# Values, modulation blocks and first scores placed inside the query/key head pipeline of a two-layer backbone

## What was changed

The twelve value groups become steps of the head pipeline (nine to twenty-three); their evictions, before on ScalarE and VectorE in turns, go to VectorE; the staging of the context values moves from `scr` to `maskt`, and the ring of exponentials begins with the part over the rotation tables. Four modulation blocks (4 to 7 of layer 0) are spread over the pipeline, at steps 7, 11, 15 and 19, and their matmuls go between those of `s0` and of the value groups. The loads of later blocks are let go at step 6 instead of 19. The attention's first six score steps follow pipeline steps 26 to 31. The attention still carries six modulation blocks, the MLP of layer 0 now eight. In the seam norms all multiplications by the statistic go to VectorE, and seven of eight modulations to ScalarE (before: four each on VectorE and ScalarE).

```diff
@@ tile_norm
-                    tt(tmr[:, u, :], xT[:, t, kc, cs], rsr[:, ru, cs], ALU.mult, [b_xT[kc][t], b_rs[ru]], [b_tm[u]], eng=("pool" if kc % 2 else "dve"))
+                    tt(tmr[:, u, :], xT[:, t, kc, cs], rsr[:, ru, cs], ALU.mult, [b_xT[kc][t], b_rs[ru]], [b_tm[u]])
-                    if kc % 2:
+                    if kc != 3:
@@ attn_alloc
-        A["P_ring"] = Ring(range(12)); ...
-        A["main_ring"] = Ring([0, 1, 2, 3]); A["aux_ring"] = Ring([4, 5, 6, 7])
+        A["P_ring"] = Ring(list(range(4, 12)) + list(range(4))); ...
+        A["main_ring"] = Ring([0, 1, 2, 3]); A["aux_ring"] = Ring([4, 5, 6])
@@ qk_items, s0
                     for kc in range(8):
                         mm(ps[:, bk, :], sv[:, kc, oc * 128:(oc + 1) * 128], hT[:, kc, sl], kc == 0, kc == 7,
                            [blk.buf, b_hT[kc][t]], [b_ps[bk]], inc=(kc == 7))
+                        if tiny_q and kc < 7:
+                            tiny_q.pop(0)()
@@
-    def v_proj(blk):
...
+    def v_group(blk, tc):
+        def f():
+            ensure(blk)
+            sv = v8(wsl[:, blk.slot, :])
+            nvst = maskt[:].rearrange("p a n -> p (a n)")[:, 0:1024].rearrange("p (j c) -> p j c", j=4)
             t = tc // 4
-            bk = bank_ring.next()
+            bk = A["aux_ring"].next()
             for kc in range(8):
                 mm(ps[:, bk, 0:256], hT[:, kc, tc * 128:(tc + 1) * 128], sv[:, kc, 256:512], kc == 0, kc == 7,
                    [blk.buf, b_hT[kc][t]], [b_ps[bk]], inc=(kc == 7))
+                if tiny_q and kc < 7:
+                    tiny_q.pop(0)()
             if tc < 8:
...
+                cp("dve", A["V"][:, 4 + tc, :, 0:128], ps[:, bk, 0:256].rearrange("p (h n) -> p h n", h=2), [b_ps[bk]], [A["b_V"][1 + t]])
+                return
+            cp("dve", nvst[:, tc - 8, :], ps[:, bk, 0:256], [b_ps[bk]], [b_early[0], b_early[1]])
+            cp("act", A["V"][:, 4 + tc, :, 0:128], nvst[:, tc - 8, :].rearrange("p (h n) -> p h n", h=2), [b_early[0], b_early[1]], [A["b_V"][3]])
+            if tc == 11:
+                S.dma("sp", o_nv.rearrange("(j p) c -> p j c", p=128), nvst, reads=[b_early[0], b_early[1]], chan=A["b_scr"][2])
+        return f
@@ build, the pipeline
-    NX[19] = [attn_hold_off]
-    for s_, cur in enumerate(pipeline_steps([it[:5] for it in qitems], [0, 1, 2, 3, 4])):
+    def rebank():
+        A["main_ring"].items = [4, 5, 6]
+        A["aux_ring"].items = [7]
+        drain()
+    att, att_last = attention_steps()
+    exq = [mod_blk(0, hb, spread=True) for hb in range(4, 4 + 4)]
+    NX.setdefault(6, []).append(attn_hold_off)
+    for i, s_ in enumerate((9, 10, 11, 12, 14, 15, 16, 18, 20, 21, 22, 23)):
+        NX.setdefault(s_, []).append(v_group(bkv, i))
+    for i, e_ in enumerate(exq):
+        NX.setdefault((7, 11, 15, 19)[i], []).extend([drain, e_])
+    NX.setdefault(23, []).append(rebank)
+    NX.setdefault(24, []).append(lambda: release(bq0))
+    NX.setdefault(25, []).extend(att[0:2])
+    NX.setdefault(28, []).append(lambda: release(bq1))
+    NX.setdefault(30, []).append(lambda: release(bkv))
+    for i in range(6):
+        NX.setdefault(26 + i, []).append(att[2 + i])
+    for s_, cur in enumerate(pipeline_steps([(it[0], it[1], it[2], it[4], it[3]) for it in qitems], [0, 1, 2, 4, 3])):
         steps.extend(cur)
         if s_ in NX:
             steps.extend(NX[s_])
-    steps.append(lambda: v_proj(bkv))
-    steps.append(lambda: (release(bq0), release(bq1), release(bkv)))
-    att, att_last = attention_steps()
-    ex0 = [mod_blk(0, hb, spread=True) for hb in range(4, 10)]
+    att = att[8:]
+    ex0 = [mod_blk(0, hb, spread=True) for hb in range(8, 12)] + [mod_blk(1, hb, spread=True) for hb in range(2)]
@@ build, the MLP of layer 0
-    extras0 = [[(0, 10)], [(0, 11)]] + [[(1, 2 * i), (1, 2 * i + 1), rp[i]] for i in range(5)] + [[lambda: ret_rcs()]]
+    rest = [(1, hb) for hb in range(2, 10)]
+    extras0 = [[rest.pop(0)], [rest.pop(0)]]
+    for i in range(5):
+        k_ = len(rest) // (5 - i)
+        extras0.append(rest[:k_] + [rp[i]])
+        del rest[:k_]
+    extras0.append([lambda: ret_rcs()])
```

More of the change, by code:

```diff
@@ L605, in attn_alloc @@
         A["b_cvb"] = S.dma_buf("cvb")
-        A["P_ring"] = Ring(range(12)); A["qn_ring"] = Ring(range(4)); A["t1_ring"] = Ring([(tmr[:, 0, :], b_tm[0]), (tmr[:, 1, :], b_tm[1]), (A["t1c"], Buf("t1c"))])
-        A["main_ring"] = Ring([0, 1, 2, 3]); A["aux_ring"] = Ring([4, 5, 6, 7])
+        A["P_ring"] = Ring(list(range(4, 12)) + list(range(4))); A["qn_ring"] = Ring(range(4)); A["t1_ring"] = Ring([(tmr[:, 0, :], b_tm[0]), (tmr[:, 1, :], b_tm[1]), (A["t1c"], Buf("t1c"))])
+        A["main_ring"] = Ring([0, 1, 2, 3]); A["aux_ring"] = Ring([4, 5, 6])
         A["ntm_ring"] = Ring([(A["scr"][:, i * 512:(i + 1) * 512], A["b_ntm"][i]) for i in range(2)]
```

## The program it belongs to

```python
def adaln_params(cond, w, b):
    m = (jax.nn.silu(cond) @ w + b)[:, None, :]
    return jnp.split(m, 6, axis=-1)

def attn_qkv(h, w_qkv, q_norm, k_norm, use_rope):
    qkv = h @ w_qkv
    ...
    q = rms_norm(q, q_norm)
    k = rms_norm(k, k_norm)
    if use_rope:
        q = axial_rope(q)
        k = axial_rope(k)
    return q, k, v
...
for i in range(DEPTH):
    mc = adaln_params(c_ctx[None, :], w_mod[i], b_mod[i])
    ms = adaln_params(c, w_mod[i], b_mod[i])
    hp = modulate(rms_norm(xp, norm_g[i, 0]), mc[0], mc[1])
    hs = modulate(rms_norm(xs, norm_g[i, 0]), ms[0], ms[1])
    ...  # attention (i = 0; its new k and v are outputs) or retention (i = 1)
    xp = xp + mc[2] * op
    xs = xs + ms[2] * os_
    hp = modulate(rms_norm(xp, norm_g[i, 1]), mc[3], mc[4])
    hs = modulate(rms_norm(xs, norm_g[i, 1]), ms[3], ms[4])
    xp = xp + mc[5] * sq_relu_mlp(hp, mlp_w1[i], mlp_w2[i])
    xs = xs + ms[5] * sq_relu_mlp(hs, mlp_w1[i], mlp_w2[i])
```

## Baseline

| what | before |
|---|---|
| time, median of 3 runs | 1368.98 us |
| time of the profiled execution | 1368.96 us |
| its span (slowest core, core 6) | 1367.4 us |
| busy: PE | 1225.5 us (90%) |
| busy: VectorE (DVE) | 761.2 us (56%) |
| busy: ScalarE (ACT) | 538.6 us (39%) |
| busy: GpSimd (POOL) | 205.1 us (15%) |
| chain that ended last, PE's share | 75% |
| chain that ended last: VectorE, DMA, ScalarE | 8%, 6%, 4% |
| load of a modulation block, issue to landing | 9.8 us median, 24 blocks |
| matmuls of the modulation blocks, busy | 100.7 us, 768 matmuls |

### One profiled run, no edit

One profiled execution on the slowest core, in us unless ns is written; L12 is line 12 of the kernel. 1 busy time (PEld: TensorE's weight loads), 2 busy tenths in 40 slices (PEclk: granted clock), 3 DMA queues, 4 the chain that ended last, 5 costly groups with the idle time before them and its releaser, 6 DMA issues.

```text
span 1367.4 us, 21936 instructions; the slowest of 8 cores (1354.9 to 1367.4 us)
## 1 busy us (share of the span) xinstructions
PE 1225.5 (90%) x7437; PEld 643.9 (47%) x7570; DVE 761.2 (56%) x1246; ACT 538.6 (39%) x804; POOL 205.1 (15%) x284
## 2 busy tenths in 40 slices
PE   1577889899999999997989999898999999999995
PEld 0233467654444444443455655565444444444443
DVE  3277223337566556664575646474674566655555
ACT  1388679846311221112464545453552211122132
POOL 3145000003100000000133232322230000000000
PEclk8789899999999999998999999999999999999997
DMA  9902623501651356455211312223236133133013
GB/s 170 232 33 40 108 55 64 90 5 30 160 89 35 68 97 115 85 100 98 57 32 17 92 40 70 49 60 74 52 62 120 36 62 60 34 62 53 10 62 124
DMA packets 20701, 99.20 MB, mean 73 GB/s; under 512 B 3184, under 2 KB 6256, under 8 KB 10992
## 3 DMA queue, kind: packets, MB, share of 16 engines
q0 software_dynamic: 11696, 75.01, 31.0%
q1 hardware_dynamic: 8896, 22.77, 4.9%
HBM read 161.24 MB, written 11.53 MB: 126 GB/s over the span
## 4 chain that ended last, share of the span: by engine, by line
PE 75%; DVE 8%; DMA 6%; issue 5%; ACT 4%; POOL 1%; DVEq 0%; ACTq 0%; POOLq 0%; SPq 0%
PE ps L296 73%; ACT arena L307 2%; DVE tmr L311 2%; DMA wsl<-wqkv 2%; DMA xT<-xin 2%; DVE arena L311 1%; DMA wsl<-w_mod 1%; DVE xT L320 1%; PE ps L299 1%; DMA nv<-arena 1%; DMA wsl<-w 1%; DVE rsr L311 1%; ACT hT L307 1%; DVE smallt L1225 1%; DVE arena L320 0%
## 5 line engine op out<-in xcount | busy, mean ns | idle before, releaser
L296 PE MATMUL ps<-hT,wsl 128*128 128x512 bf16 x2479 | 577.1, 385 | 26.4 <-ACT hT L307 7.4
L307 ACT ACTIVATE arena<-ps 128x512 f32<-128x512 f32 (+2 forms) x332 | 250.8, 768 | 499.0 <-PE ps L296 483.8
L296 PE MATMUL ps<-arena,wsl 128*128 128x512 bf16 (+1 forms) x1879 | 406.6, 368 | 7.0 <-DMA wsl<-w 4.4
L296 PEld LDWEIGHTS ps<-hT,wsl 128*128 128x128 bf16 x2544 | 249.2, 99 | 322.8 <-issue 47.4
L320 DVE SCALAR_TENSOR_TENSOR xT<-ps,modT,xT 128x512 f32<-128x512 f32 (+1 forms) x392 | 284.1, 738 | 103.8 <-PE ps L296 80.4
L296 PEld LDWEIGHTS ps<-arena,wsl 128*128 128x128 bf16 x1920 | 182.2, 98 | 196.1 <-issue 9.8
L311 DVE TENSOR_TENSOR arena<-arena 128x512 bf16<-128x512 f32 x192 | 135.0, 704 | 204.7 <-ACT arena L307 203.2
L296 PE MATMUL ps<-arena 128*128 128x129 bf16 (+2 forms) x1273 | 140.4, 255 | 20.1 <-DVE hT L326 8.2
L296 PE MATMUL ps<-scT,wsl 128*128 128x2 bf16 x768 | 100.7, 165 | 27.2 <-DMA wsl<-w_mod 20.1
L296 PEld LDWEIGHTS ps<-arena 128*128 128x128 bf16 x1296 | 93.6, 98 | 50.4 <-issue 26.2
L307 ACT ACTIVATE hT<-xT 128x512 bf16<-128x512 f32 (+1 forms) x98 | 57.1, 592 | 109.8 <-DVE xT L320 94.3
(11 more groups left out here) (94 smaller groups left out, 712.8 us busy)
## 6 DMA issues: line engine op xcount, KB each, us to landing
wsl<-w POOLq DMA_DIRECT2D x32, 1024.0 KB, 8.5
wsl<-w_mod POOLq DMA_DIRECT2D x24, 1024.0 KB, 9.8
wsl<-wr POOLq DMA_DIRECT2D x8, 1024.0 KB, 9.6
xT<-xin SPq DMA_DIRECT2D x3, 2048.0 KB, 18.5
yT<-xT SPq DMA_DIRECT2D x8, 512.0 KB, 3.3
wsl<-wqkv POOLq DMA_DIRECT2D x3, 1024.0 KB, 26.6
ns<-rsr SPq DMA_DIRECT2D x11, 256.0 KB, 4.6
wsl<-wo POOLq DMA_DIRECT2D x2, 1024.0 KB, 8.6
```

The source lines that it names most:

```text
L296: return S.op("pe", lambda: nc.tensor.matmul(out, lhsT, rhs, start=start, stop=stop), r, w, inc)
L307: return S.op("act", lambda: nc.scalar.activation(out=out, in_=in_, func=func, **kw), r, w)
```

## On the chip

New time over old: 1.0187, so slower.

The changed kernel takes 1394.32 us (median of 8 runs), the kernel before 1369.48 us (median of 8); the ratio is 1.0187, with a 95% interval of 1.0168 to 1.0206. In some executions the cores of a die run at a lower clock and take longer; two of the eight of the kernel before did, and ratios and profiles here leave such executions out. The changed kernel is about 25 us slower. The profiled execution's span is 1390.6 us on its slowest core, core 1.

A forecast was written before the change was run, and what follows sets the result against it. The prediction saw no engine full in the head, with load waits through one free weight slot limiting the gain. Head +4, first MLP -7 and seam norms -5 summed to -8 us, giving 1361 us, range 1338 to 1380.

The forecast's parts named there:

- 4 us lost in the head: Head, up to the first products with the values: the change was to cost 4 us net in the forecast's sum.
- 7 us given back by the first MLP: Layer 0 MLP, where TensorE is full: the modulation blocks that leave it were to give back about 7 us.
- 5 us by the seam norms: Seam norms: 15 us of VectorE work saved by faster multiplications and moved modulations, 5 us of it on the path.
- 9 us for the first wait: Head pipeline: TensorE was to wait about 9 us for the first modulation block's load, also delaying tile 1's norm.
- 3 to 5 us for two others: Head pipeline: TensorE was to wait 3 to 5 us for each of the next two modulation blocks' loads.
- the strongest way to be wrong: Head: load waits twice as long, also holding up ScalarE and GpSimd, would cost 35 us and end at about 1385 us.
- the 11.4 us of the write of nv: End of the head: the first exponential was said to wait 11.4 us for this write, which the change removes.
- six score steps: End of the head before: about 1.0 us each, ending near 181 us; the change removes this separate 6 us ramp.
- The first products: Products with the values, after the head: forecast to begin near 181 us before the change, at 180 to 190 us after.
- Perfectly packed: Head: values filling TensorE's 14 us of gaps would end it near 160 us, 21 us sooner; the prediction disbelieved this.

## Afterwards

### Why the prediction was wrong

It forecast 1361 us, 8 us less than before: 4 us lost in the head (all up to the first products with the values), 7 us given back by the first MLP, 5 us by the seam norms. The kernel took 1394.3 us, 25 us more than before. Up to the output projection it lost 28.9 us, the first MLP gave back 3.8 us, and the seam norms nothing that the runs show. So the step that failed is the head's 4 us, and it failed twice over: the waits for the loads were priced too low, and the end of the head before was read too late.

**The main cause was named, but priced too low.** The four modulation blocks in the head pipeline stream through one free weight slot, and TensorE, which works in order, stands for their loads: 12.7, 6.0, 5.7 and 1.8 us, 26.2 us in all. With the loads left out and every matmul kept in its place the kernel took 1365.4 us; with the four blocks back in the attention and the MLP it took 1368.8 us, the time before. So the loads cost 28.9 us, and all the rest of the change together is worth 4 us at most. The prediction allowed 9 us for the first wait, 3 to 5 us for two others and nothing for the fourth, about 17 us. It called waits of twice that the strongest way to be wrong and put the end of that at 1385 us; the waits were one and a half times as long, and the kernel was past that time already, since the gains set against them were not there. What it missed in the first wait was the queue: the second load of cached values waits 8.4 us there for the first one, and the weights' load stands behind both. With that load issued first, the kernel took 1385.0 us. The waits also bring a lower granted clock. It was 0.63 in the window in which TensorE stood for the first load (window us, length, busy PE, PEld, DVE, ACT, POOL, granted clock, DMA's share, GB/s):

```profile
76.00:89.50 13.50, 0.83 (x2) 0.01 (x1) 3.25 (x4) 2.72 (x5) 4.78 (x5) 0.63 0.68 88
```

In the 25 us from 75 us it was 0.69 against 0.86 with the loads left out; from 100 to 125 us, 0.73 against 1.00. The Trainium skill ("TensorE: Matmul & The Clock Gate", What's actually happening) says that TensorE falls back to 1.2 GHz when it is idle and that activity lifts it to 2.4 GHz; these windows, means over stretches at the two levels, agree. Up to the output projection TensorE was busy 207.0 us with the loads and 199.9 us without them, for the same number of matmuls of the same shapes: 7 us of the loss are slower matmuls, and 22 us are longer waits (26.2 us for loads, less some 4 us of other waits that they replaced).

**The end of the head was read too late.** The prediction took the 11.4 us of the write of nv in the chain of waits for a wait of the first exponential, added six score steps, and put the first products with the values near 181 us. They began at about 169.5 us. Eight exponentials ran before the wait for nv; it held back only the ninth, under the products of the earlier ones, and TensorE stood 3.8 us. So some 12 us of the gain expected from removing the write and the separate score steps had never been lost. The first products, forecast for 180 to 190 us, came at about 199.5 us. Of the 30 us by which they moved, the forecast had 4; about 12 us more are the start read too late, and about 14 us the waits and the clock beyond what it allowed. At the output projection the difference was still 28.9 us (287.8 against 316.7 us): hardly anything of it was made up in the attention.

**The gap in the pipeline was not TensorE's to fill.** Perfectly packed, the values would have disappeared into 14 us of gaps and the head would have ended 21 us sooner; the prediction doubted this because of the loads and of gaps that the norms leave. With values and scores in the pipeline but without the blocks, and so without these loads, the output projection began at 284.8 us against 287.8 us: they are worth 3 us (4.2 us by the medians of the eight cores). In that kernel ScalarE was busy 9.55 of the 10 us between 150 and 160 us, where the exponentials now stand between the norms' own functions (columns as above; ScalarE is ACT):

```profile
150.00:160.00 10.00, 8.62 (x39) 3.44 (x37) 3.00 (x4) 9.55 (x15) 1.06 (x2) 1.00 0.85 161
```

The freed wait came back in another form: the ring's new order makes the ninth exponential wait for the write of nk, which lies in the part that it now reaches soon after the write is issued. TensorE stood 3.1 us for it there, 3.8 us for nv before. That ScalarE and this wait are what keeps the gain small is a reading of these rows; how much more would be gained without them was not tried.

**The blocks in the first MLP: right mechanism, two thirds of the size.** The prediction gave 7 us back. The MLP's stage with the blocks in the pipeline and no loads took 358.8 us, with them put back 363.5 us: 4.7 us (4.4 us by the medians of the eight cores), against 3.1 us (5.2 us) that their matmuls cost in the pipeline.

**The seam norms gave nothing.** The prediction put 5 us on the path. VectorE's multiplication did fall, from a median of 1384 to 684 ns once GpSimd no longer ran its own beside it, as forecast. But the number of these multiplications doubled, from 36 to 72, and the path went with the modulations to ScalarE, at 0.80 us each. The waits of TensorE at the first seam (timeline, idle time in brackets) show it, before and then after the change:

```profile
351.84 0.38 PE L296 MATMUL ps<-hT,wsl 128*128 128x512 bf16 x1 [2.27 <-DVE hT L317]
```

```profile
381.89 0.38 PE L296 MATMUL ps<-hT,wsl 128*128 128x512 bf16 x1 [2.48 <-ACT hT L307]
```

The wait changed its name and kept its length. With all of the change but the blocks in place the two later stages, which hold the seams, took 363.5 and 719.0 us against 362.1 and 717.6 us before. No run had the seam norms alone.

### What to carry to other kernels

Before work with streamed weights is put into another stage's gaps, compare the time from the last use of a slot to the first use of what is loaded next with the load's own time: here one or two pipeline steps against 9 to 11 us, and every microsecond short was paid by the in-order engine and by all that it feeds. Issue order in a queue counts too: a load that waits for another delays everything behind it, and issuing the needed load first was worth 9 us here. A DMA piece of 11 us in the chain of waits is not 11 us of a standing engine; read the idle time in that engine's own timeline before taking it as a gain.

### What the runs showed of the hardware

26.2 us of waits for loads cost 28.9 us, and 7.8 us less of them gave back 9.3 us. That the first two numbers lie so close is in part chance: the load waits replaced some 4 us of other waits, and some 7 us came from matmuls at a lower granted clock (0.88 against 0.94 up to the output projection).

The two writes of nk, 256 KB each, took 4.0 us from issue to landing in the median before and 8.7 us after. With the blocks put back they took 9.4 us; three loads of modulation weights were issued there in the 18 us ahead of the first of them, and DMA's share was 1.00 from 160 to 170 us. The slots of the projection weights are released earlier there, at steps 24 to 30 of the pipeline, which is what lets the last two of these loads be issued.

VectorE's multiplication of two tensors in SBUF took 1384 ns in the median of 36 where GpSimd multiplied in turns with it, and 679 to 693 ns in all 72 cases where it didn't. The Trainium skill ("SBUF — State Buffer", SBUF: two separate sides) says that the two engines share a port pair under an exclusive lock, which a VectorE operation with two SBUF inputs needs when GpSimd reads SBUF; the two durations agree with that, though no run here took the lock by itself.
